# SSD branch: column sums of dA from four fp32r products of ones with a triangle times dA

## The chip, the cores and the metric

The kernel runs on one core of one Trainium2 chip. The metric is the device time of one execution in microseconds. Time before: 2544.89 us, the median of 3 runs (2540.96 to 2545.34). Engines: TensorE (PE), VectorE (DVE), ScalarE (ACT), GpSimd (POOL), SyncE (SP, which only issues transfers).

## The reference, cut to what matters

One layer of a streaming encoder: a modulated RMSNorm, an input projection, two mixers side by side (a Mamba-2 SSD scan and a forgetting attention), an output projection, a mixture of experts, a final norm. 2048 prompt rows and 64 sample rows are processed. The part touched is inside the SSD scan:

```
a_cum = jnp.cumsum(dA, axis=2)
seg = a_cum[:, :, :, None] - a_cum[:, :, None, :]
decay = jnp.exp(jnp.where(causal, seg, -jnp.inf))
cb = jnp.einsum('bctgn,bcsgn->bctsg', Cm, Bm)
y_diag = jnp.einsum('bctsg,bctsgh,bcsghp->bctghp', cb, decay, x)
```

For each of the 8 heads the kernel needs, on every partition s, the running sum of dA over all t as a row of 128 numbers. It takes tiles of 128 rows, so one tile is one chunk.

## The kernel before

The program runs in stages, each a block with a barrier behind it: modulation, the SSD branch (`ssd_branch`, about 45 to 485 us of the profile), the projection of q, k and v, attention, the output projection, the experts, the final norm. Only the SSD branch is touched.

In it 17 tiles of 128 rows (16 of the prompt, the last of the 64 sample rows) run through a software pipeline. Every engine has a function `step(i)` and executes its instructions in the order written. In `step(i)` the "front" works on tile i (its projection, its dt and dA) and the "back" on the tile before it (convolution, decay, outputs, state). A further `step(NT)` has a back alone.

TensorE in one step: `project(i, 0)` (24 products of 432 columns on fp32r halves: high, low), then waits for `dt_ready` and `st_ready`, the two small sums L436 and L437, a transpose L438, a wait for `conv_first`, and the column sums L442: per head one fp32 product with dA of that head spread over 128 columns as the stationary side and the triangle `c.tri` as the moving one, into `p_h` (8 products, shown as 16 passes). Then `project(i, 1)`, the transposes of `xbc` (L451, after `xbc_ready`, and L456) and C times B (L457, L458), `project(i, 2)`, the transposes of the next x (L413), the outputs L469 and L472, the new state's product L475, the transposes of `zx` (L485).

VectorE in one step: the convolution (L675, 18 instructions), L682 to L688, the decay's exponent `seg` from `p_h` (L691, after `at_done`), `xn` (L649), `xdt` (L700, after `xs_ready`), `mm` (L704), a chain of nine instructions of 16 columns for dt (L717 to L727), `lf`, `dt` and `dA` (L730 to L738, `dt_ready`), the modulated rows `h` (L656, from PSUM) and the low halves `ah_lo` (L662, two instructions, `h32` minus `h_hi`; ScalarE makes `h_hi` in L537 and L539), the output y (L746 to L754), the state (L758 to L771, `st_ready`).

ScalarE makes `xs` (L558) from the transposes L451. GpSimd has only two instructions a step: `yskip` (L629, after `xs_ready`) and `xw` (L633, after `xdt_ready` and `e_ready`).

Of the kernel before, what the change touches and what calls it, by code (L numbers as in the profile page):

```python
# [5 lines left out]
F32 = mybir.dt.float32  # L6
F32R = mybir.dt.float32r
# [3 lines left out]
ALU = mybir.AluOpType  # L11
AX = mybir.AxisListType

P = 128
# [6 lines left out]
NT = NT_P + 1  # L21
# [3 lines left out]
H = 8  # L25
# [20 lines left out]
LINE = 128  # L46
# [225 lines left out]
def ssd_branch(nc, c, a, weights, staged, qkv_weights):  # L272
# [6 lines left out]
    with ExitStack() as ctx:  # L279
        sb = lambda n, s, d=F32: ctx.enter_context(nc.sbuf_tensor(n, s, d, align_bytes=LINE))  # L280
        sem = stage_semaphores(nc, ctx, "a_")
        w_hi, w_lo = weights
        seg, mm = sb("seg", [P, H, P]), sb("mm", [P, H, P])
        conv, xbc = sb("conv", [P, NC, P]), sb("xbc", [P, NC, P])
        y, yskip = sb("y", [P, DS]), sb("yskip", [P, DS])
# [9 lines left out]
        dt, dA = sb("dt", [P, H]), sb("dA", [P, H])  # L295
        e_in, e_out = sb("e_in", [P, 3 * H]), sb("e_out", [P, 3 * H])
        xs, xdt, xw = sb("xs", [P, DS]), sb("xdt", [P, DS]), sb("xw", [P, DS])
        b_tok = sb("b_tok", [P, P])
        state, cdl = sb("state", [P, DS]), sb("cdl", [P, 4])
        ssm_rows, ssm0 = sb("ssm_rows", [P, 2, P]), sb("ssm0", [P, 2, P])  # L300
        pb = lambda n, w: ctx.enter_context(nc.psum_tensor(n, [P, w], F32))
# [17 lines left out]
            "ssm0_copied"))  # L319
        skip_ready, wb_loaded, conv_first = sem("skip_ready"), sem("wb_loaded"), sem("conv_first")  # L320
        qh_loaded = sem("qh_loaded")

        block = ctx.enter_context(nc.Block())
        LAST = NT - 1
# [80 lines left out]
        @block.tensor  # L405
        def _(pe):
            def turn_x(i, back):

                pe.wait_ge(xn_ready, i + 2)
                if back:  # L410
                    pe.wait_ge(seg_ready, i)
                for k in range(KD):
                    last = pe.transpose(p_h[:, k * P:(k + 1) * P], xn[:, k * P:(k + 1) * P], c.ident[:])  # L413
                last.then_inc(xT_done, 1)

            def project(i, g, back):
                if back:
                    pe.wait_ge(zx_ready, i * 3 - 2 + g)
                for k in range(KD):
                    if g == 0 and k % 4 == 0:  # L420
                        pe.wait_ge(hlo_ready, i * 2 + 1 + k // 4)
                    if isinstance(i, int) and i == 0 and g == 0:
                        pe.wait_ge(staged.split, k + 1)
                    cols = slice(g * GW, (g + 1) * GW)
                    last = product3(pe, p_zx[:, g * 512:g * 512 + GW], h_hi[:, k, :], h_lo[:, k, :], w_hi[:, k, cols], w_lo[:, k, cols],
                                    k == 0, k == KD - 1)
                last.then_inc(proj_done, 1)

            def step(i, nxt=True, front=True, back=True):
                if front:  # L430
                    project(i, 0, back)
                if back:

                    pe.wait_ge(dt_ready, i)
                    pe.wait_ge(st_ready, i)
                    pe.matmul(p_s[:, 0:H], c.tri[:], dA[:], start=True, stop=True)  # L436
                    pe.matmul(p_s[:, H:2 * H], c.ones[:], dA[:], start=True, stop=True)  # L437
                    pe.transpose(p_lft, lf[:], c.ident[:]).then_inc(s_done, 1)  # L438

                    pe.wait_ge(conv_first, i)  # L440
                    for hh in range(H):
                        last = pe.matmul(p_h[:, hh * P:(hh + 1) * P], dA[:, hh:hh + 1].to_broadcast([P, P]), c.tri[:],  # L442
                                         start=True, stop=True)
                    last.then_inc(at_done, 1)
                if front:
                    project(i, 1, back)
                if back:

                    pe.wait_ge(xbc_ready, i)
                    for q in range(4):  # L450
                        last = pe.transpose(p_xs[:, q * P:(q + 1) * P], xbc[:, q, :], c.ident[:])  # L451
                    last.then_inc(xs_T, 1)

                    pe.wait_ge(lft_ready, i)
                    pe.wait_ge(ein_step, i)
                    pe.transpose(p_y[:, 0:P], xbc[:, 4, :], c.ident[:])  # L456
                    pe.matmul(p_cb[1], xbc[NST:, 4, :], xbc[NST:, 5, :], start=True, stop=True)  # L457
                    pe.matmul(p_cb[0], xbc[0:NST, 4, :], xbc[0:NST, 5, :], start=True, stop=True).then_inc(btok_T, 1)  # L458
                if front:
                    project(i, 2, back)  # L460
                if nxt:
                    turn_x(i, back)
                if back:
                    pe.wait_ge(m_ready, i)
                    pe.wait_ge(xdt_ready, i)
                    pe.wait_ge(xs_ready, i)
                    for hh in range(H):
                        cols = slice(hh * HD, (hh + 1) * HD)
                        last = pe.matmul(p_xs[:, cols], mm[:, hh, :], xdt[:, cols], start=True, stop=True)  # L469
                    last.then_inc(yd_done, 1)  # L470
                    pe.wait_ge(btok_ready, i)
                    pe.matmul(p_y[:], xbc[:, 5, :], state[:], start=True, stop=True).then_inc(yo_done, 1)  # L472
                    pe.wait_ge(xw_ready, i)
                    pe.wait_ge(lft_ready, i)
                    pe.matmul(p_s[:], b_tok[:], xw[:], start=True, stop=True).then_inc(sm_done, 1)  # L475
                if front:

                    pe.wait_ge(zx_ready, i * 3 + 3)
                    if nxt:
                        pe.wait_ge(h32_act, i + 2)  # L480
                        pe.wait_ge(h32_dve, i + 2)
                    elif back:
                        pe.wait_ge(seg_ready, i)
                    for q in range(NC):
                        last = pe.transpose(p_h[:, q * P:(q + 1) * P], zx[:, DTF + DS + q * P:DTF + DS + (q + 1) * P], c.ident[:])  # L485
                    last.then_inc(xbc_T, 1)

            def ssm_out(tiles):
                pe.wait_ge(st_ready, tiles + 1)
                pe.wait_ge(y_ready, tiles + 1)  # L490
                for g in range(2):
                    for j in range(2):
                        at = (2 * g + j) * P
                        last = pe.transpose(p_y[:, at:at + P], state[:, at:at + P], c.ident[:])
                last.then_inc(ssm_T, 1)

            turn_x(-1, back=False)
            step(0, back=False)
            with pe.Fori(1, LAST - 1) as i:
                step(i)  # L500
            step(LAST - 1)
            step(LAST, nxt=False)
            ssm_out(LAST)
            pe.wait_ge(ssm_in, 64)
            for j in range(2):
                last = pe.transpose(p_xs[:, j * P:(j + 1) * P], ssm0[:, j, :], c.ident[:])
            last.then_inc(ssm0_T, 1)
            pe.wait_ge(ssm0_copied, 1)
            pe.wait_ge(ssm_copied, 1)
            step(NT, nxt=False, front=False)  # L510
            ssm_out(NT)
# [108 lines left out]
        @block.gpsimd  # L620
        def _(pool):
            heads = lambda t: t.rearrange("p (h d) -> p h d", d=HD)
            wide = lambda t: t.unsqueeze(2).to_broadcast([P, H, HD])

            def step(i):

                pool.wait_ge(xs_ready, i)
                pool.wait_ge(y_ready, i)
                pool.tensor_tensor(heads(yskip[:]), heads(xs[:]), wide(c.params[:, 3 * H:4 * H]), ALU.mult).then_inc(skip_ready, 1)  # L629
                pool.wait_ge(xdt_ready, i)  # L630
                pool.wait_ge(e_ready, i)
                pool.wait_ge(st_ready, i)
                pool.tensor_tensor(heads(xw[:]), heads(xdt[:]), wide(e_out[:, 2 * H:]), ALU.mult).then_inc(xw_ready, 1)  # L633

            with pool.Fori(1, NT + 1) as i:
                step(i)

        @block.vector
        def _(dve):
# [24 lines left out]
            def step(i, nxt=True, front=True, back=True, group=0):  # L664
# [42 lines left out]
                if front:  # L707
# [8 lines left out]
                    t = lambda s: t16[:, s, :]  # L716
# [19 lines left out]
                        rows = slice(0, DEC)  # L736
                    dve.tensor_copy(dt[rows, :], t(0)[rows, 0:H])
                    dve.tensor_tensor(dA[rows, :], t(0)[rows, 0:H], c.neg_a[rows, :], ALU.mult).then_inc(dt_ready, 1)  # L738
                if nxt:
                    modulate(i, group)  # L740
                if back:
# [29 lines left out]
                        last = dve.tensor_tensor(sv, sv, p_s[rows, g * 256:(g + 1) * 256], ALU.add)  # L771
                    last.then_inc(st_ready, 1)

            dve.memset(xraw[:, :, 0:CW - 1], 0.0).then_inc(conv_step, 1)
            dve.memset(state[:], 0.0).then_inc(st_ready, 1)
            dve.sem_inc(y_ready, 1)
# [1955 lines left out]
```

## Time and profile before

| | |
|---|---|
| median of 3 runs | 2544.89 us |
| the profiled execution | 2546.67 us, its span 2545.0 us, mean granted clock 0.94 |
| TensorE busy | 2270.0 us (89%) |
| VectorE busy | 1375.0 us (54%) |
| ScalarE busy | 980.8 us (39%) |
| GpSimd busy | 732.2 us (29%) |

The shares are means over stages with different limits. To cost a change in one stage, read that stage alone: first the busy time of each engine in a window, then one turn of the loop in the timeline, instruction by instruction. A row of the timeline is the start in us, the duration in us (of several instructions merged, from the first start to the last end), engine, line, operation, what it writes and reads, shapes and count; in brackets the idle time of the engine just before, and what ended it. Instructions of one engine overlap a little, so a start can lie before the end of the one ahead.

### The profile page before, as it was taken

To read this page: it belongs to the slowest core of one execution; us is meant where nothing else is said; L and a number is where in the kernel's file an instruction comes from. 1 tells how busy PE (TensorE), PEld (TensorE's weight loads), DVE (VectorE), ACT (ScalarE), POOL (GpSimd) and SP (SyncE) were. 2 spreads that over 40 slices of the span, in tenths; PEclk is the share of its full clock that TensorE was granted. 3 is DMA by queue.
4 is the path that set the end of the run, shared out by engine and by line. 5 is a ranking of instruction groups with operands and counts; after the bars stand their busy time and mean duration, and the time that the engine had idled before them with its cause. 6 is when DMAs were issued, how large, how long until landed. Compare 5 with 4: busy or idle time off the path is not lost. (4 is left out here: it accounts for less than half of the span.)

```text
span 2545.0 us, 35256 instructions
## 1 busy us (share of the span) xinstructions
PE 2270.0 (89%) x11464; PEld 1763.3 (69%) x11465; DVE 1375.0 (54%) x2803; ACT 980.8 (39%) x1730; POOL 732.2 (29%) x754
## 2 busy tenths in 40 slices
PE   4999999689999699999996999849999999999970
PEld 2899998467778556655654877638888888888850
DVE  2688888621110366666654677652345562435667
ACT  2566665311111145555555433221233451223533
POOL 0001111000000357777773012122323342223330
PEclk8999999799999789999997999969999999999985
DMA  6422221477763645555503644254567884557867
GB/s 221 180 78 87 73 80 57 160 238 252 262 211 112 150 110 105 107 106 104 106 13 125 199 150 133 96 207 92 181 195 244 286 286 118 152 141 237 278 205 280
DMA packets 191554, 408.40 MB, mean 160 GB/s; under 512 B 66490, under 2 KB 73960, under 8 KB 188032
## 3 DMA queue, kind: packets, MB, share of 16 engines
q1 hardware_dynamic: 153968, 272.98, 34.1%
q0 software_dynamic: 26704, 93.99, 13.6%
q10 hardware_dynamic: 10784, 40.18, 4.3%
q8 instruction: 54, 0.88, 0.1%
q14 instruction: 44, 0.36, 0.0%
HBM read 296.57 MB, written 110.53 MB: 160 GB/s over the span
## 5 line engine op out<-in xcount | busy, mean ns | idle before, releaser
L1400 POOL TENSOR_TENSOR c_acc<-c_acc,c_pr 128x512 f32<-128x512 f32 (+3 forms) x320 | 340.3, 1063 | 75.1 <-ACT c_pr L1522 34.3
L1522 ACT ACTIVATE c_pr<-c_ps,neg_f 128x512 f32<-128x512 f32 (+2 forms) x360 | 207.9, 595 | 162.3 <-PE c_ps L1466 155.6
L1552 DVE TENSOR_REDUCE c_mx<-c_pm 128x1 f32<-128x512 f32 (+3 forms) x304 | 178.9, 613 | 57.7 <-PE c_pm L1422 39.9
L257 PE MATMUL p_zx<-wa_hi,ah_hi 128*128 128x432 f32 x408 | 155.0, 380 | 11.3 <-DVE wa_lo L252 6.6
L1422 PE MATMUL c_pm<-c_km,c_q 66*128 66x512 f32 (+1 forms) x336 | 144.2, 445 | 22.7 <-DMA c_km<-f_k 16.3
L257 PE MATMUL x_pd<-x_d_hi,x_m_hi 128*128 128x512 f32 x344 | 141.0, 410 | 12.0 <-DVE x_m_lo L2514 12.0
L1475 PE MATMUL c_po<-c_pr,c_vv 128*64 128x512 f32 (+3 forms) x720 | 151.2, 522 | 0.0
L258 PE MATMUL p_zx<-wa_lo,ah_hi 128*128 128x432 f32 x408 | 149.2, 366 | 0.0
L259 PE MATMUL p_zx<-wa_hi,ah_lo 128*128 128x432 f32 x408 | 149.2, 366 | 0.0
L2427 ACT ACTIVATE x_sg<-x_pg 128x512 f32<-128x512 f32 x42 | 25.1, 599 | 317.4 <-PE x_pg L259 252.3
L629 POOL TENSOR_TENSOR yskip<-xs,params 128x512 f32<-128x512 f32 x17 | 26.4, 1552 | 416.8 <-ACT xs L558 416.8
L1460 PE MATMUL c_ps<-c_q,c_k 128*128 128x512 f32 (+2 forms) x360 | 136.6, 381 | 2.5 <-DMA c_vv<-in_cache_v_dram 2.5
L258 PE MATMUL x_pd<-x_d_lo,x_m_hi 128*128 128x512 f32 x344 | 137.2, 399 | 0.0
L259 PE MATMUL x_pd<-x_d_hi,x_m_lo 128*128 128x512 f32 x344 | 136.9, 398 | 0.0
L1466 PE MATMUL c_ps<-c_q,c_k 97*128 97x512 f32 (+2 forms) x360 | 136.3, 380 | 0.5 <-DVE c_q L1579 0.5
L257 PE MATMUL x_pu<-x_u_hi,x_x_hi 128*128 128x512 f32 x336 | 136.0, 405 | 0.0
L2302 POOL DMA_INDIRECT x<-x_out,x_dst x43 | 81.3, 1891 | 187.0 <-DVE x_out L2522 181.9
L257 PE MATMUL x_pg<-x_g_hi,x_x_hi 128*128 128x512 f32 x336 | 133.9, 399 | 1.0 <-DVE x_x_lo L2504 1.0
L258 PE MATMUL x_pg<-x_g_lo,x_x_hi 128*128 128x512 f32 x336 | 133.5, 397 | 0.0
L259 PE MATMUL x_pg<-x_g_hi,x_x_lo 128*128 128x512 f32 x336 | 133.4, 397 | 0.0
L259 PE MATMUL x_pu<-x_u_hi,x_x_lo 128*128 128x512 f32 x336 | 132.9, 396 | 0.0
L1185 DVE SCALAR_TENSOR_TENSOR b_lo<-b_pu,b_hi 128x512 fp32r<-128x512 f32 (+1 forms) x40 | 24.4, 611 | 200.5 <-ACT b_hi L1124 200.5
(394 smaller groups left out, 5705.0 us busy)
## 6 DMA issues: line engine op xcount, KB each, us to landing
x_raw_g<-in_w_gate_dram SPq DMA_DIRECT2D x32, 1024.0 KB, 7.3
x_raw_u<-in_w_up_dram SPq DMA_DIRECT2D x32, 1024.0 KB, 7.8
x_raw_d<-in_w_down_dram ACTq DMA_DIRECT2D x30, 1024.0 KB, 8.2
b_wa<-in_w_ada_dram POOLq DMA_DIRECT2D x16, 1024.0 KB, 6.7
c_k<-k_hi SPq DMA_DIRECT2D x14, 672.0 KB, 13.9
h_hi<-ah_hi SPq DMA_DIRECT2D x17, 512.0 KB, 2.6
h_lo<-ah_lo SPq DMA_DIRECT2D x17, 512.0 KB, 3.4
d_mix<-mix SPq DMA_DIRECT2D x17, 512.0 KB
```

Of the source, the lines that this page charges most:

```text
L257: pe.matmul(out, a_hi, b_hi, start=start, stop=False)
L258: pe.matmul(out, a_hi, b_lo, start=False, stop=False)
L259: return pe.matmul(out, a_lo, b_hi, start=False, stop=stop)
L629: pool.tensor_tensor(heads(yskip[:]), heads(xs[:]), wide(c.params[:, 3 * H:4 * H]), ALU.mult).then_inc(skip_ready, 1)
L1400: pool.tensor_tensor(acc[:, ci % 2, cols], acc[:, ci % 2, cols], pr[:, i % RING, cols], ALU.add).then_inc(acc_done, 1)
L1422: last = pe.matmul(p_m[x % 2][:, 0:w * P], q2[0:KR, s, u["tile"] * P:(u["tile"] + 1) * P], km[:, s, kc], start=True, stop=not masked)
L1460: pe.matmul(out[:, cols], k1[:, s, kc], q1[:, s, qc], start=True, stop=False)
L1466: pe.matmul(out[:, cols], k2[0:ROW + 1, s, kc], q2[0:ROW + 1, s, qc], start=False, stop=True).then_inc(s_done, 1)
L1475: pe.matmul(p_o[ci % 2][half * HD:(half + 1) * HD, cols], vv[:, it["h"] % 2, it["key"], :], pr[:, i % RING, cols], start=it["kb"] < 2, sto ...
L1522: act.activation(pr[:, n % RING, cols], p_s[n % NPS][:, cols], ACT.Exp, bias=c.neg_f[:, it["h"], it["key"]:it["key"] + 1]).then_inc(exp_do ...
L1552: dve.tensor_reduce(mx[:, u % 2, pc["slot"]:pc["slot"] + 1], src, AX.X, ALU.max).then_inc(mx_done, 1)
L2302: nc.gpsimd.indirect_dma_start(out=c.x2, out_offset=bass.IndirectOffsetOnAxis(ap=dst[:, 0:1], axis=0), in_=out[:], in_offset=None, compute ...
```

## The change

Before the loop a tile of ones in fp32r is made. VectorE splits `dA` into a high part (rounded to fp32r) and a low part (what is left), in `dA_hl`. GpSimd multiplies each of them by the triangle for all 8 heads at once: `steps_hi` and `steps_lo`, [128, 8, 128]. TensorE then sums over the partitions with ones as the stationary side: for each half of the heads one product with `steps_hi` and one with `steps_lo`, 512 columns each, added up in PSUM. `steps_hi` and `steps_lo` lie in the same memory as `seg` and `mm`, so GpSimd waits for `m_ready` (seg has been read) ahead of the one and for `yd_done` (mm has been read) ahead of the other.

```diff
+        with (nc.sbuf_tensor("steps_hi", [P, H, P], F32R, align_bytes=LINE) as steps_hi,
+              nc.sbuf_tensor("steps_lo", [P, H, P], F32R, align_bytes=LINE) as steps_lo):
+            pass
         seg, mm = sb("seg", [P, H, P]), sb("mm", [P, H, P])
...
@@ TensorE, step @@
                     pe.wait_ge(conv_first, i)
-                    for hh in range(H):
-                        last = pe.matmul(p_h[:, hh * P:(hh + 1) * P], dA[:, hh:hh + 1].to_broadcast([P, P]), c.tri[:],
-                                         start=True, stop=True)
+                    pe.wait_ge(steps_ready, i)
+                    for half in range(2):
+                        out, hs = p_h[:, half * 512:half * 512 + 512], slice(4 * half, 4 * half + 4)
+                        pe.matmul(out, ones_r[:], steps_hi[:, hs, :], start=True, stop=False)
+                        last = pe.matmul(out, ones_r[:], steps_lo[:, hs, :], start=False, stop=True)
                     last.then_inc(at_done, 1)
...
@@ GpSimd @@
+            over = lambda t: t.unsqueeze(2).to_broadcast([P, H, P])
+            tri = c.tri[:].unsqueeze(1).to_broadcast([P, H, P])
+
+            def step(i, first=False):
+
+                pool.wait_ge(dlo_ready, i)
+                if not first:
+                    pool.wait_ge(m_ready, i * 1 - 1)
+                pool.tensor_tensor(steps_hi[:], tri, over(dA_hl[:, 0, :].bitcast(F32)), ALU.mult)
+                if not first:
+                    pool.wait_ge(yd_done, i * 1 - 1)
+                pool.tensor_tensor(steps_lo[:], tri, over(dA_hl[:, 1, :].bitcast(F32)), ALU.mult).then_inc(steps_ready, 1)
                 pool.wait_ge(xs_ready, i)
...
@@ VectorE, step, behind dA @@
+                    dve.wait_ge(dt_ready, i + 1)
+                    if back:
+                        dve.wait_ge(steps_ready, i)
+                    dve.tensor_copy(dA_hl[:, 0, :], dA[:]).then_inc(dhi_ready, 1)
+                    dve.wait_ge(dhi_ready, i + 1)
+                    dve.tensor_tensor(dA_hl[:, 1, :], dA[:], dA_hl[:, 0, :].bitcast(F32), ALU.subtract).then_inc(dlo_ready, 1)
```

Left out: the allocation of `ones_r` and `dA_hl`, four semaphores, TensorE's one wait for the ones, VectorE's copy that makes them, and the first call of GpSimd's `step(1, first=True)` ahead of its loop.

## Rows read from the trace of the kernel before

**Rows 1.** Window view: stretch, then busy us (count) by engine, clock, DMA, GB/s.

```profile
105.00:465.00 360.00, 351.32 (x2098) 319.05 (x2096) 306.19 (x990) 225.60 (x461) 38.37 (x30) 0.98 0.23 83
```

**Rows 2.** Timeline, VectorE, one turn of the SSD loop.

```profile
258.11 0.69 DVE L700 TENSOR_TENSOR xdt<-xs,dt 128x512 f32<-128x512 f32 x1
259.41 0.69 DVE L704 TENSOR_TENSOR mm<-seg,p_s 128x512 f32<-128x512 f32 x1 [0.61 <-ACT seg L564]
...
260.61 0.17 DVE L717 TENSOR_TENSOR t<-zx,params 128x16 f32<-128x16 f32 x1
260.81 0.17 DVE L718 TENSOR_TENSOR t<-t,sign 128x16 f32<-128x16 f32 x1
...
263.14 0.16 DVE L738 TENSOR_TENSOR dA<-t,neg_a 128x8 f32<-128x8 f32 x1
263.83 1.37 DVE L656 TENSOR_SCALAR h<-p_h,mod_t 128x128 f32<-128x128 f32 x4 [0.54 <-PE p_h L413]
266.00 1.29 DVE L662 TENSOR_TENSOR ah_lo<-h,ah_hi 128x512 fp32r<-128x512 f32 x2 [0.80 <-ACT ah_hi L537]
...
285.72 0.16 DVE L738 TENSOR_TENSOR dA<-t,neg_a 128x8 f32<-128x8 f32 x1
```

**Rows 3.** Timeline, TensorE, around the column sums and the transposes of xbc.

```profile
250.29 1.95 PE L442 MATMUL p_h<-tri,dA 128*128 128x128 f32 x16
252.00 0.44 PE L257 MATMUL p_zx<-wa_hi,ah_hi 128*128 128x432 f32 x1
...
256.79 0.60 PE L451 MATMUL p_xs<-ident,xbc 128*128 128x128 f32 x4
```

**Rows 4.** Timeline, ScalarE, the same turn.

```profile
257.43 0.60 ACT L558 ACTIVATE xs<-p_xs 128x512 f32<-128x512 f32 x1
```

**Rows 5.** Timeline, GpSimd, from 256 to 273 us.

```profile
258.11 1.59 POOL L629 TENSOR_TENSOR yskip<-xs,params 128x512 f32<-128x512 f32 x1 [20.00 <-ACT xs L558]
259.65 1.04 POOL L633 TENSOR_TENSOR xw<-xdt,e_out 128x512 f32<-128x512 f32 x1
```

**Rows 6.** Timeline, TensorE, products of 512 fp32r columns in the next stage.

```profile
801.00 0.39 PE L259 MATMUL b_pv<-wb_hi,b_h_lo 128*128 128x512 f32 x1
...
801.92 0.39 PE L257 MATMUL b_pv<-wb_hi,b_h_hi 128*128 128x512 f32 x1
```

**Rows 7.** Timeline, GpSimd and VectorE, the turn of tile 15 of the SSD loop.

```profile
420.27 1.12 POOL L629 TENSOR_TENSOR yskip<-xs,params 128x512 f32<-128x512 f32 x1 [24.06 <-ACT xs L558]
...
420.42 1.53 DVE L700 TENSOR_TENSOR xdt<-xs,dt 128x512 f32<-128x512 f32 x1
```

**Rows 8.** Timeline, GpSimd and VectorE, in attention; in the last row VectorE was first.

```profile
993.28 1.29 POOL L1400 TENSOR_TENSOR c_acc<-c_acc,c_pr 128x512 f32<-128x512 f32 x1
...
993.56 1.56 DVE L1564 TENSOR_TENSOR c_dg<-ident,c_nm 128x512 fp32r<-128x512 f32 x1
...
913.46 0.69 DVE L1564 TENSOR_TENSOR c_dg<-ident,c_nm 128x512 fp32r<-128x512 f32 x1
```

**Rows 9.** Timeline, VectorE and GpSimd, in the experts.

```profile
1806.94 4.49 DVE L2510 TENSOR_TENSOR x_d_lo<-x_raw_d,x_d_hi 128x2048 fp32r<-128x2048 f32 x2 [1.28 <-ACT x_d_hi L2410]
...
1807.54 1.74 POOL L2287 COPY x_wg<-slots 128x2 int32 x1
```

**Rows 10.** Groups by form, stretches of attention: busy us, mean ns, idle us before.

```profile
L1579 DVE CAST c_q<-c_px 1x512 fp32r<-1x512 f32 x29 | 20.2, 697 | 1.5 <-PE c_px L1438 0.7
...
L1400 POOL TENSOR_TENSOR c_acc<-c_acc,c_pr 128x128 f32<-128x128 f32 x64 | 31.7, 496 | 12.9 <-ACT c_pr L1522 4.0
```

**Rows 11.** Timeline, TensorE's wait for xbc of tile 15, and the window after it.

```profile
418.01 0.66 PE L451 MATMUL p_xs<-ident,xbc 128*128 128x128 f32 x4 [2.95 <-ACT xbc L552]
...
419.70:423.10 3.40, 3.40 (x11) 3.13 (x10) 3.40 (x6) 2.14 (x6) 2.17 (x2) 0.51 0.00 0
```

**Rows 12.** Timeline, VectorE, the last tile with a front.

```profile
448.67 0.15 DVE L738 TENSOR_TENSOR dA<-t,neg_a 64x8 f32<-64x8 f32 x1
...
452.36 0.69 DVE L751 TENSOR_TENSOR y<-y,yskip 128x512 f32<-128x512 f32 x1
```

More of the change, by code:

```diff
@@ L298, in ssd_branch @@
         b_tok = sb("b_tok", [P, P])
+        ones_r, dA_hl = sb("ones_r", [P, P], F32R), sb("dA_hl", [P, 2, H], F32R)
         state, cdl = sb("state", [P, DS]), sb("cdl", [P, 4])
@@ L321, in ssd_branch @@
         qh_loaded = sem("qh_loaded")
+        onesr_ready, dhi_ready, dlo_ready, steps_ready = map(sem, ("onesr_ready", "dhi_ready", "dlo_ready", "steps_ready"))
         block = ctx.enter_context(nc.Block())
@@ L498, in _ @@
             step(0, back=False)
+            pe.wait_ge(onesr_ready, 1)
             with pe.Fori(1, LAST - 1) as i:
@@ L623, in _ @@
             wide = lambda t: t.unsqueeze(2).to_broadcast([P, H, HD])
-            def step(i):
+            over = lambda t: t.unsqueeze(2).to_broadcast([P, H, P])
[8 more added lines that the diff above has]
+                pool.tensor_tensor(steps_lo[:], tri, over(dA_hl[:, 1, :].bitcast(F32)), ALU.mult).then_inc(steps_ready, 1)
                 pool.wait_ge(xs_ready, i)
@@ L633, in step @@
                 pool.tensor_tensor(heads(xw[:]), heads(xdt[:]), wide(e_out[:, 2 * H:]), ALU.mult).then_inc(xw_ready, 1)
-            with pool.Fori(1, NT + 1) as i:
+            step(1, first=True)
+            with pool.Fori(2, NT + 1) as i:
                 step(i)
@@ L772, in step @@
                     last.then_inc(st_ready, 1)
+            dve.tensor_copy(ones_r[:], c.ones[:]).then_inc(onesr_ready, 1)
             dve.memset(xraw[:, :, 0:CW - 1], 0.0).then_inc(conv_step, 1)
```

## The prediction

> **What bounds the kernel now.** I read the views in this order: the busy time by window, then the timeline of one turn of the SSD loop for each engine, then the places elsewhere where a GpSimd `tensor_tensor` and a VectorE instruction meet. Nothing outside the SSD stage is touched, so the question is the length of that stage.
>
> The window view shows TensorE busy 351.32 of 360 us, VectorE 306.19, GpSimd 38.37 [rows 1]. TensorE sets the pace. One turn lasts 285.72 - 263.14 = 22.58 us, from one `dA` to the next [rows 2]. But VectorE is close behind: in that turn it idles only where a bracket says so, 0.61 us for ScalarE's `seg`, 0.54 us for TensorE's transposes before `h`, 0.80 us for ScalarE's `ah_hi` before `ah_lo` [rows 2]. So a turn has some two microseconds of play on VectorE, and anything that makes VectorE wait longer than that is seen in full.
>
> **What the change removes.** The 16 passes of L442 start at 250.29 and the next product at 252.00: 1.71 us of TensorE [rows 3]. The four products of 512 columns on fp32r operands cost what such products cost elsewhere: five starts in a row from 801.00 to 801.92, so 0.92 us for four [rows 6]. Gain on TensorE 0.79 us a turn; alone it could take a turn to 21.79 us, and no more.
>
> **What it adds on VectorE.** Two instructions of 8 columns behind `dA`, each waiting for the one before: such dependent ones follow each other every 0.20 us (260.61, 260.81) [rows 2]. `dA` starts at 263.14, so the high part starts at 263.35, the low part at 263.56 and is there at 263.73. L656 then starts at about 263.70 against 263.83 before, because TensorE now hands over its transposes earlier. So these two are hidden by the 0.54 us wait. The copy of ones, once, and four more semaphores are taken at nothing (cover: the load of the weights ahead of the loop; 0.5 us if uncovered).
>
> **What it adds on GpSimd.** Two multiplications of 128x1024. No row shows one. Nearest: `xw`, also with one operand spread along its columns, 1.04 us for 512 columns [rows 5]; the 128-column form of c_acc takes 0.496 us [rows 10]. With some 0.2 us of fixed cost, 2 x 1.04 - 0.2 = 1.9 us. Ends: 1.8 us, and 2.33 us if it goes like c_acc, whose form without spread operands takes 1.29 us for 512 [rows 8] (2 x 1.29 - 0.25). I take S = 1.9, since `xw` has the same kind of operands. The Trainium skill, page GPSIMD Engine Reference, section Elementwise — side-by-side cycle accounting, gives 4497 ns for a `tensor_tensor` of 2048 fp32 columns, about 2.25 us for 1024 by halving; with that estimate the sum below would come out some 10 us higher; the row of `xw` speaks for less.
>
> As work this is hidden: GpSimd is idle from 260.69 until the next `xs` 20 us on [rows 5], and TensorE needs the result only in front of the next L442, at 250.29 + 22.58 = 272.87.
>
> **What it does to VectorE.** Here is the step that decides. Two rows show that a VectorE instruction with two operands in SBUF and a GpSimd `tensor_tensor` exclude each other, for the whole instruction of whoever came first. In attention, c_acc starts at 993.28 for 1.29 us; `c_dg` starts at 993.56 and takes 1.56 us; where VectorE came first the same form takes 0.69. It ends 0.55 us after GpSimd does [rows 8]. In this very stage, `yskip` starts at 420.27, ahead of `xdt` at 420.42, and `xdt` takes 1.53 us instead of 0.69 [rows 7, 2]. The other way round, when both start at 258.11, `yskip` takes 1.59 us [rows 5] instead of 1.12 [rows 7]. VectorE instructions that read PSUM are not held: `c_q` (L1579) takes its 697 ns all through the stretch of attention in which c_acc keeps GpSimd at work [rows 10]. The page SBUF — State Buffer of the Trainium skill, section SBUF: two separate sides, states this as a lock held for a full instruction; it speaks against this change, and both traced meetings agree. Who is next when both wait, it does not say; the rows of the experts do in part: a small GpSimd copy started at 1807.54 is done at 1809.28, just when the first of two adjoining VectorE subtractions (from 1806.94, 4.49 us for both, so over at about 1809.2) has ended, not after the second [rows 9]. So GpSimd gets in between two adjoining VectorE instructions.
>
> Walk through a turn, in the clock of the old one. GpSimd starts `steps_hi` at 263.81 and holds until 265.71. L656 reads PSUM, is free, ends at 265.07. The first L662 (`h32` and `h_hi`, both SBUF) could start at 266.00 - 0.79 = 265.21 by its other input, waits until 265.71 and ends 0.55 later, 266.26. Meanwhile `steps_lo` (its `yd_done` is long past) has queued, 0.15 us behind `steps_hi`, so it gets the ports at 266.26; 0.14 us of its start-up is already behind it, and it ends at 268.02. The second L662 is queued behind that: it ends at 268.57. Before, both were done at 267.29 [rows 2]. That is +1.28 us for everything behind it on VectorE: y, the state, the convolution, the next turn. In general 2S - 2.52. Conv and y instructions come after 268.57 and meet no GpSimd work; GpSimd's waits for `m_ready` and `yd_done` hold nothing else up.
>
> A second, smaller meeting. `xs` starts at 257.43 [rows 4], 0.04 us after TensorE's transposes L451 (256.79, 0.60 us) [rows 3]. TensorE is early now, so `xs` comes earlier and `yskip` gets ahead of `xdt`, as at 420.27 [rows 7]. `xdt` then loses 0.84 us, of which the 0.61 us wait behind it [rows 2] hides most: 0.2 us. Bounds 0 and 0.84.
>
> **Sum.** 15 turns in which VectorE prepares another tile (tiles 1 to 15): 15 x (1.28 + 0.2) = 22.2 us. The first turn is ahead of the steady state and gains TensorE's 0.8 us. The last tile has no L662; there the part `dA` is ready near 448.8, the builds would hold the ports until 453.28, and L751, due at 452.36, ends at 453.83 instead of 453.05 [rows 12]: +0.8. Together +22.2 us: profiled 2546.67 + 22.2 = 2568.9, and the median of the runs is 1.8 us lower than the profiled execution, 2544.89 + 22.2 = 2567.1. The turn becomes 24.06 us, TensorE works 21.79 of it and waits 2.3 us, at L435 for `st_ready`, which VectorE gives with L771, behind all of that.
>
> **The rivals.**
> - *The clock falls too* (0.14). The wait of 2.95 us in front of TensorE at 418.01 is followed by a stretch of 3.4 us at a granted 0.51 [rows 11], the 1.2 GHz level. For: 2.3 us of waiting once a turn is near it. Against: it is shorter, and TensorE has those 2.3 us to lose (3.4 us at half speed lose 1.7). What it delays is L451 and so `xs`; an estimate of 0.6 us a turn, 15 x 0.6 = 9 us: 2576.
> - *VectorE keeps the ports for both halves of L662* (0.10). Then L662 ends at 265.71 + 0.55 + 0.65 = 266.91, `steps_lo` at 268.67, L751 waits a little: -0.1 + 0.2 a turn. About 2546, no change. Against it stand rows 9, for it only that the two instructions adjoin.
> - *The ports are not held for long* (0.10), the case on the other side. If a build in which one operand is a single number per row for 128 columns holds the ports only in part, L662 runs as early as its inputs allow: `h` at 265.07, the halves at 265.9 and 266.55, 0.74 us sooner than before. 15 x 0.74 + 0.8 = 12 us faster, 2533; more than TensorE's 0.79 a turn is not to be had. It decides from S = (2.52 - 0.2) / 2 = 1.16 us downward. `yskip` and `xw` have such an operand, and `yskip` held `xdt` up all the same [rows 7], so it is unlikely.
> - *More is held* (0.06): L656 too, or y's first instruction. With L656 cut into by `steps_lo`, L662 ends near 270.3, 3 us a turn: 2590. [rows 10] speak against it for PSUM operands.
> - That the four products don't save 0.79 us changes nothing: TensorE has 2.3 us to spare in the forecast.
>
> **How the numbers follow.** Forecast 0.60: 2567, with its own range 2556 to 2582 (S = 2.33 gives 15 x 2.34 = 35 us, so 2580; S = 1.8 without the second meeting gives 16 us, so 2561; some room below for a partial hold). With the clock case up to 2588, and down to 2545 so that the case of no change is in: some 84% lies inside, the faster case and the worst lie outside. About 0.2%, or 5 us, is what a measurement of this kernel tells from no change. Slower 0.60 + 0.14 + 0.06 = 0.80, same 0.10, faster 0.10.
>
> **What the profile after would show.** The turn, from one `dA` to the next: 24.1 us (22.0 in the faster case, 22.6 in the same). L662 no longer a pair of 1.29 us: the first held till `steps_hi` ends, the second some 2.3 us long. The builds 1.9 and, with the wait for the ports, some 2.3 us. TensorE idle 2.3 us a turn ahead of L436, released by L771, granted clock near 1. `yskip` at 1.1 us and `xdt` at 1.5. What would make it wrong: L662 still 0.65 us each beside a build, or builds under 1.2 us.

## The result, and the profile after

The changed kernel takes 2573.08 us (median of 4 runs, 2566.62 to 2576.36); the kernel before, run beside it, takes 2543.05. The ratio is 1.0112 [1.0095, 1.0129] (95% interval in brackets, here and below): slower by 1.1%. The profiled execution took 2576.36 us with a span of 2574.7, so the spans differ by 29.7 us. Forecast was +22.2. The turns below are read from one profiled execution of each kernel.

The page after, first its span, then busy time by engine:

```profile
span 2574.7 us, 34931 instructions
...
PE 2276.9 (88%) x11260; PEld 1754.9 (68%) x11261; DVE 1417.0 (55%) x2838; ACT 978.8 (38%) x1730; POOL 794.5 (31%) x788
```

GpSimd has 62 us more than before, VectorE 42. The window view of the loop after (columns as in [rows 1]):

```profile
105.00:423.00 318.00, 298.14 (x1617) 262.84 (x1615) 288.04 (x840) 188.53 (x391) 82.74 (x52) 0.96 0.20 74
```

TensorE, which had been busy 98% of its window [rows 1], is busy 94% here. What it waited for in the same stretch (engine, what it waited for, us in total, times, longest) is nearly all the state that VectorE makes:

```profile
PE p_s L441 <- DVE state L796: 17.7, 13, 2.1
...
PE p_zx L257 <- DVE ah_lo L681: 2.2, 6, 0.4
```

Now one turn on VectorE, from one `dA` (274.26) to the next (300.31); L719, L675, L681, L771 and L757 were L700, L656, L662, L746 and L738 in [rows 2]:

```profile
269.09 1.53 DVE L719 TENSOR_TENSOR xdt<-xs,dt 128x512 f32<-128x512 f32 x1
...
274.26 0.16 DVE L757 TENSOR_TENSOR dA<-t,neg_a 128x8 f32<-128x8 f32 x1
274.46 0.17 DVE L761 CAST dA_hl<-dA 128x8 fp32r<-128x8 f32 x1
274.67 0.17 DVE L763 TENSOR_TENSOR dA_hl<-dA,dA_hl 128x8 fp32r<-128x8 f32 x1
274.77 1.37 DVE L675 TENSOR_SCALAR h<-p_h,mod_t 128x128 f32<-128x128 f32 x4
276.06 3.68 DVE L681 TENSOR_TENSOR ah_lo<-h,ah_hi 128x512 fp32r<-128x512 f32 x2
279.66 0.68 DVE L771 TENSOR_TENSOR y<-p_y,e_out 128x512 f32<-128x512 f32 x1
...
300.31 0.16 DVE L757 TENSOR_TENSOR dA<-t,neg_a 128x8 f32<-128x8 f32 x1
```

and the same turn on GpSimd:

```profile
268.86 1.22 POOL L647 TENSOR_TENSOR yskip<-xs,params 128x512 f32<-128x512 f32 x1 [14.32 <-ACT xs L566]
270.71 1.04 POOL L651 TENSOR_TENSOR xw<-xdt,e_out 128x512 f32<-128x512 f32 x1 [0.63 <-DVE xdt L719]
274.99 1.90 POOL L641 TENSOR_TENSOR steps_hi<-tri,dA_hl 128x1024 fp32r<-128x1024 f32 x1 [3.24 <-DVE dA_hl L763]
276.85 2.35 POOL L644 TENSOR_TENSOR steps_lo<-tri,dA_hl 128x1024 fp32r<-128x1024 f32 x1
```

Read the two together. The first half of L681 ends some 0.5 us behind `steps_hi` (276.89), the second some 0.5 us behind `steps_lo` (279.20). The pair that took 1.29 us now takes 3.68, although it no longer waits for ScalarE in this turn. The time that VectorE is held counts as busy time of the held instruction. From `dA` to the start of y it is 5.40 us now (274.26 to 279.66). Before it was 4.07, since y started at 267.21, and `dA` at 263.14 [rows 2]:

```profile
267.21 0.68 DVE L746 TENSOR_TENSOR y<-p_y,e_out 128x512 f32<-128x512 f32 x1
```

The rest of the turn in the same way: from y to `xdt` 13.48 us in both kernels, from `xdt` to the next `dA` 5.03 before and 5.17 now. 4.07 + 13.48 + 5.03 = 22.58, and 5.40 + 13.48 + 5.17 = 24.05.

The turn is not the same all along. Differences of the starts of successive `dA`, first from the second to the fifteenth, then the turns to the last two:

```
before   22.58 or 22.59, thirteen times                                       sum 293.62   then 26.83, 23.19
after    24.22 24.04 24.05 24.51 24.19 24.50 24.20 26.05 24.20 24.52 24.20 26.07 24.20   sum 318.94   then 28.28, 23.76
```

The shortest turns, 24.04 and 24.05, are the forecast's 24.06. The first, 24.22, lies before any fall of the clock in this loop; the other longer ones come with the clock. The window view at a wait of TensorE and of the 6.8 us behind it:

```profile
282.60:284.60 2.00, 0.00 (x0) 0.00 (x0) 1.87 (x6) 1.90 (x2) 0.00 (x0) 1.00 0.39 133
...
284.60:291.40 6.80, 6.71 (x21) 6.03 (x22) 6.70 (x28) 1.63 (x2) 0.00 (x0) 0.50 0.38 154
```

and in TensorE's timeline the ends of two such waits, this one and the one a turn earlier:

```profile
260.64 0.36 PE L441 MATMUL p_s<-dA,tri 128*128 128x8 f32 x2 [0.51 <-DVE state L796]
...
284.69 0.57 PE L441 MATMUL p_s<-dA,tri 128*128 128x8 f32 x2 [2.09 <-DVE state L796]
```

Six times in the loop (from 189.1, 236.8, 284.6, 335.8, 383.6 and 434.8 us) the granted clock goes to half, the 1.2 GHz level: four times for 3.4 us, twice for 6.8. Each time TensorE had just waited 2.09 us for the state. (A seventh fall, from 445.1 us, has its counterpart in the kernel before [rows 11].) Not every such wait is followed by a fall: those that end at 139.19 and 163.24 us (2.08 and 2.09) are not, the next six of that length are. Behind such a stretch the transposes L458 come late, and `xs` with them, as ScalarE's timeline shows after the stretch from 236.8:

```profile
244.36 0.60 ACT L566 ACTIVATE xs<-p_xs 128x512 f32<-128x512 f32 x1 [0.72 <-PE p_xs L458]
```

`xs` is then too late for `yskip` to get ahead: `xdt` takes 0.69 us in these turns. In the turn after, `ah_hi` is late, both builds go ahead of L681 (2.17 and 0.68 us), and from `dA` to y it is 5.55 us instead of 5.40: that is the turn of 24.20. TensorE, itself behind, has less to wait for (0.51 us at 260.64), the clock holds, and the next wait is 2.1 us again. So from 189 us on it falls every second turn here.

### The profile page after: what moved, and what is told of

Read it like the earlier page. It is cut to its first block and busy times, and to the rows that moved or that the text cites. A ratio compares the mean times of both kernels' runs of the same rounds, so it can differ in the third digit from the quotient of the medians.

```text
span 2574.7 us, 34931 instructions
## 1 busy us (share of the span) xinstructions
PE 2276.9 (88%) x11260; PEld 1754.9 (68%) x11261; DVE 1417.0 (55%) x2838; ACT 978.8 (38%) x1730; POOL 794.5 (31%) x788
## 5 line engine op out<-in xcount | busy, mean ns | idle before, releaser
L257 PE MATMUL b_pu<-b_h_hi,wb_hi 128*128 128x512 f32 (+1 forms) x320 | 121.7, 380 | 12.4 <-DVE wb_lo_early L1184 11.6
```

The lines of the kernel that those rows point to most:

```text
L257: pe.matmul(out, a_hi, b_hi, start=start, stop=False)
```

## The experiments

Theory: GpSimd's two builds and VectorE's `ah_lo` exclude each other for whole instructions, and that alone takes the turn from 21.8 to 24.1 us. Rivals: the new products are to blame and not the builds; any GpSimd work slows VectorE, whatever it does; the clock makes the turn and not only the excess over 24.05. The first four kernels shared a chip and their runs of the kernel before, the last three another.

### The products kept, nothing built

```diff
-                        pe.matmul(out, ones_r[:], steps_hi[:, hs, :], start=True, stop=False)
-                        last = pe.matmul(out, ones_r[:], steps_lo[:, hs, :], start=False, stop=True)
+                        pe.matmul(out, near, far, start=True, stop=False)
+                        last = pe.matmul(out, near, far, start=False, stop=True)
...
-                pool.tensor_tensor(steps_hi[:], tri, over(dA_hl[:, 0, :].bitcast(F32)), ALU.mult)
...
-                pool.tensor_tensor(steps_lo[:], tri, over(dA_hl[:, 1, :].bitcast(F32)), ALU.mult).then_inc(steps_ready, 1)
+                pool.sem_inc(steps_ready, 1)
```

Left out: how `near` and `far`, two constant parts of `ones_r`, are made. The decay isn't the reference's here.

> GpSimd builds nothing; the four products run on two constant tiles instead (so the decay is not the reference's). Everything else of the change stays: the split of dA on VectorE, the four products, the semaphores. Port theory: L662 is a pair of about 1.3 us again and starts sooner, since TensorE's transposes come 0.8 us earlier; a turn of about 22.0 us (21.84 plus 0.2 for xdt behind yskip) against 22.58 before and 24.05 to 24.5 changed; about 10 us faster than before, ratio 0.996. Rival, that the loss comes from the instructions put on VectorE or from the order on TensorE: a turn of 23 us or more, slower than before.

Twelve turns of 21.83 us; about 22.0 was expected. VectorE's pair, in the timeline:

```profile
258.40 1.47 DVE L677 TENSOR_TENSOR ah_lo<-h,ah_hi 128x512 fp32r<-128x512 f32 x2
...
273.27 1.53 DVE L715 TENSOR_TENSOR xdt<-xs,dt 128x512 f32<-128x512 f32 x1
```

Each half takes its bare 0.69 us. TensorE doesn't wait at the sums: the builds are the whole loss, and without them the products give the 0.75 us a turn (22.58 to 21.83) that they were to give. `xdt` is at 1.53 here as well, so that meeting with `yskip` belongs to the early `xs`, not to the builds.

The expected total, a ratio of 0.996, was missed, and the total is no measure of the turns. It is 1.0035 [1.0019, 1.005] of before (2557.04 and 2546.58 us), though its SSD stage is shorter: the next stage's first product starts at 478.4 us, 11 us earlier than before. With a wrong decay the rows reach other experts. The groups of the experts, before and in this kernel, show one block of work more (x43 for x42):

```profile
L2427 ACT ACTIVATE x_sg<-x_pg 128x512 f32<-128x512 f32 x42 | 25.1, 599 | 317.4 <-PE x_pg L259 252.3
```

```profile
L2450 ACT ACTIVATE x_sg<-x_pg 128x512 f32<-128x512 f32 x43 | 25.8, 599 | 326.7 <-PE x_pg L259 261.6
```

From the first to the last product into `x_pg` it is 752.5 us before and 769.4 here. Behind the SSD stage this profile is 25.8 us longer in all; what the other 9 us are was not looked into. So of this kernel and of the third only turns are read.

### The old products, both builds kept

```diff
-                    for half in range(2):
-                        out, hs = p_h[:, half * 512:half * 512 + 512], slice(4 * half, 4 * half + 4)
-                        pe.matmul(out, ones_r[:], steps_hi[:, hs, :], start=True, stop=False)
-                        last = pe.matmul(out, ones_r[:], steps_lo[:, hs, :], start=False, stop=True)
+                    for hh in range(H):
+                        last = pe.matmul(p_h[:, hh * P:(hh + 1) * P], dA[:, hh:hh + 1].to_broadcast([P, P]), c.tri[:],
+                                         start=True, stop=True)
```

> The builds are made as in the change, but TensorE runs the eight old fp32 products from dA and doesn't read them (the result is the reference's). Port theory: VectorE sets the turn, so the products don't matter: L662 as a pair of 3.7 us, a turn of 24.0 us. TensorE's wait ahead of the small sums is 1.3 us instead of 2.1, so the granted clock should fall seldom or never and the turns of 24.5 and 26 us go: about 22 us slower than before instead of 30, ratio 1.009. Rival, that the loss lies with the four products (they wait, or read memory slowly): a turn of 22.6 us, no change.

2573.83 us (4 runs), ratio 1.0098 [1.0081, 1.0115]. Twelve turns of 24.20, where 24.0 was expected. The new products are worth nothing once the builds run, since TensorE only waits less with the old ones: 0.51 us at the sums (1.3 was expected) and 0.60 us more for `ah_lo`. The clock is at full speed from 75 to 440 us.

```profile
285.58 0.36 PE L441 MATMUL p_s<-dA,tri 128*128 128x8 f32 x2 [0.51 <-DVE state L795]
```

That separates the two: a turn of 24.2 us with the builds and no fall of the clock. The profiled total doesn't follow the turns, though: they sum to 4.3 us less than in the changed kernel, and the spans are equal (2574.7). The pair is shaped otherwise than in the changed kernel:

```profile
277.63 3.00 DVE L680 TENSOR_TENSOR ah_lo<-h,ah_hi 128x512 fp32r<-128x512 f32 x2 [0.75 <-ACT ah_hi L544]
```

```profile
275.74 1.90 POOL L640 TENSOR_TENSOR steps_hi<-tri,dA_hl 128x1024 fp32r<-128x1024 f32 x1 [3.24 <-DVE dA_hl L762]
277.59 1.90 POOL L643 TENSOR_TENSOR steps_lo<-tri,dA_hl 128x1024 fp32r<-128x1024 f32 x1
```

`ah_hi` is ready only when `steps_hi` ends, `steps_lo` starts first and takes its bare 1.90 us, and both halves come behind the two builds; the pair ends (280.63) some 5 us behind `dA_hl`, as in the changed kernel. Whoever is held, the sum is nearly the same: from `dA` to y 5.55 us here and 5.40 there, which is the difference between turns of 24.20 and 24.05.

### The builds as memsets of the same tiles, twice over

```diff
-                pool.tensor_tensor(steps_hi[:], tri, over(dA_hl[:, 0, :].bitcast(F32)), ALU.mult)
...
+                for n, t in enumerate((steps_hi, steps_lo, steps_hi, steps_lo)):
...
+                    pool.memset(t[:].bitcast(F32), -100.0).then_inc(filled, 1)
```

> In place of the two builds GpSimd fills the same tiles with a constant, four memsets of 128x1024 one after the other (about 0.9 us each, so some 4 us in all, at the same place; the decay is not the reference's). They read nothing. If any GpSimd instruction holds the ports: L662 is held, the pair takes 2 us or more, it ends about 0.5 us later than before, turn near 23.1 us. If only those that read SBUF do: L662 is 0.65 us each, turn about 22.0 us, like the kernel without builds.

GpSimd fills the two tiles with a constant, so the decay isn't the reference's. Twelve turns of 21.83 (one execution; total not read, see above). VectorE's pair stands right among them and isn't held (0.69 us each half):

```profile
256.65 1.47 DVE L686 TENSOR_TENSOR ah_lo<-h,ah_hi 128x512 fp32r<-128x512 f32 x2
```

```profile
256.20 0.95 POOL L647 MEMSET steps_hi<- 128x1024 f32 x1 [3.86 <-PE p_xs L477]
257.31 0.96 POOL L647 MEMSET steps_lo<- 128x1024 f32 x1 [0.15 <-POOL steps_hi L647]
```

So neither writing these tiles nor GpSimd being at work holds VectorE; every GpSimd instruction that held it in these runs reads SBUF, and these memsets don't. By the page SBUF — State Buffer of the Trainium skill, section SBUF: two separate sides, the lock of a VectorE instruction with two SBUF inputs arises only against such an instruction; this trace agrees.

### The low build kept out from between the two halves

```diff
+                if not last:
+                    pool.wait_ge(hlo_ready, i * 2 + 2)
                 pool.tensor_tensor(steps_lo[:], tri, over(dA_hl[:, 1, :].bitcast(F32)), ALU.mult).then_inc(steps_ready, 1)
```

> One wait more on GpSimd: the low build starts only when both halves of L662 are done (for the last tile as before). Nothing is left out. Port theory: the high build fits beside L656, which reads PSUM; L662 ends 0.4 us earlier than before; the low build runs beside the first two instructions of y, which read PSUM, and holds the third (L776) by some 0.5 us: turn 22.7 to 22.9 us, 2 to 5 us slower than before, ratio 1.001. If GpSimd work slows VectorE wherever it stands (a share of bandwidth and no lock): turn stays at 24 us, ratio 1.010.

2551.14 us (10 runs), ratio 1.0022 [1.0009, 1.0034]; twelve turns of 22.82, inside the 22.7 to 22.9 expected. One wait on GpSimd takes back 1.2 us or more a turn. `steps_lo` has the same length and the same operands, it only starts when both halves are done:

```profile
265.55 1.99 DVE L684 TENSOR_TENSOR ah_lo<-h,ah_hi 128x512 fp32r<-128x512 f32 x2
...
268.89 1.17 DVE L779 TENSOR_TENSOR y<-y,yskip 128x512 f32<-128x512 f32 x1
```

```profile
264.49 1.90 POOL L641 TENSOR_TENSOR steps_hi<-tri,dA_hl 128x1024 fp32r<-128x1024 f32 x1 [3.23 <-DVE dA_hl L766]
267.62 1.90 POOL L646 TENSOR_TENSOR steps_lo<-tri,dA_hl 128x1024 fp32r<-128x1024 f32 x1 [1.23 <-DVE ah_lo L684]
```

The next VectorE instruction with both operands in SBUF (`yskip` added to y, L779) is held for 0.5 us in its stead. The two y instructions ahead of it read PSUM and pass freely (0.68 and 0.69 us, as before).

### Every meeting laid where VectorE reads PSUM

```diff
-                pool.wait_ge(dlo_ready, i)
+                pool.wait_ge(dhi_ready, i)
...
+                if not last:
+                    pool.wait_ge(hlo_ready, i * 2 + 2)
+                low(slice(0, 4))
+                if not first:
+                    pool.wait_ge(st_step, i * 2 - 2)
+                low(slice(4, 8)).then_inc(steps_ready, 1)
-                pool.wait_ge(xs_ready, i)
+                pool.wait_ge(xdt_ready, i)
```

`steps_hi` starts with the high part alone, the low build is cut in two, one beside the y instructions and one beside the state's, which read PSUM, and `yskip` comes behind `xdt`.

> The builds are spread over stretches in which VectorE reads PSUM: the high build starts already when the high part of dA is there (beside L656), the low build is cut into two of 128x512, the first behind both halves of L662 (beside the first two instructions of y), the second behind the state's multiplication (beside the state's addition), and yskip waits for xdt, so it can't get ahead of it. Nothing is left out. Port theory, from the turn of 22.82 us with the low build behind L662: 0.2 off for the earlier start, 0.48 off since y's third instruction is free, 0.15 off for xdt, up to 0.15 on for the convolution's start: a turn of 22.1 to 22.2 us against 22.58 before, some 6 us faster than before, ratio 0.9975. If what GpSimd costs VectorE depends on its amount and not on its place: 22.8 us or more, no gain.

2539.8 us (6 runs) against 2550.49 for the kernel before on that chip: 0.996 [0.9944, 0.9975], faster than both kernels. Twelve turns of 22.17, as expected (22.1 to 22.2).

```profile
263.18 1.78 DVE L691 TENSOR_TENSOR ah_lo<-h,ah_hi 128x512 fp32r<-128x512 f32 x2
...
266.31 0.69 DVE L786 TENSOR_TENSOR y<-y,yskip 128x512 f32<-128x512 f32 x1
...
278.37 0.68 DVE L729 TENSOR_TENSOR xdt<-xs,dt 128x512 f32<-128x512 f32 x1
```

```profile
265.04 1.04 POOL L636 TENSOR_TENSOR steps_lo<-tri,dA_hl 128x512 fp32r<-128x512 f32 x1 [1.23 <-DVE ah_lo L691]
...
268.96 1.04 POOL L636 TENSOR_TENSOR steps_lo<-tri,dA_hl 128x512 fp32r<-128x512 f32 x1 [2.88 <-DVE state L799]
```

What is left is `steps_hi` in front of the first half (1.78 us for the pair) and some 0.2 us of waiting on TensorE a turn, and of the 0.75 us a turn 0.41 arrive. The expected number has a piece of luck: the 0.15 us from `xdt` did not come (from `xdt` to `dA` it is 5.20 us, 5.17 in the changed kernel), and the 0.15 us that the convolution might have lost did not either. 12 x 0.41 = 5 us, and the spans (2539.4, and 2545.0 for the profile of the kernel before, which was not run beside it) differ by 5.6. The medians on this kernel's chip differ by 10.7 us; where the other 5 lie the two traces don't show.

### Only `yskip` behind `xdt`

```diff
-                pool.wait_ge(xs_ready, i)
+                pool.wait_ge(xdt_ready, i)
```

> The changed kernel with one thing different: GpSimd starts yskip when xdt is done, not when xs is. Nothing is left out. Theory: xdt is 0.69 us in every turn instead of 1.53, and the product with seg behind it starts 0.15 us sooner, since ScalarE's exponential hides the rest: the ordinary turn 23.9 us instead of 24.05. Rival: if all of xdt's 0.84 us were on the path, 23.2 us.

2574.72 us (one execution). This expectation missed: ordinary turns are 24.07, not 23.9. Nor are they 23.2, as the rival has it.

```profile
270.57 0.69 DVE L719 TENSOR_TENSOR xdt<-xs,dt 128x512 f32<-128x512 f32 x1
...
272.80 0.62 DVE L736 TENSOR_TENSOR t<-zx,params 128x16 f32<-128x16 f32 x1
...
275.77 0.16 DVE L757 TENSOR_TENSOR dA<-t,neg_a 128x8 f32<-128x8 f32 x1
```

```profile
271.34 1.05 POOL L647 TENSOR_TENSOR yskip<-xs,params 128x512 f32<-128x512 f32 x1 [15.31 <-DVE xdt L719]
272.34 1.04 POOL L651 TENSOR_TENSOR xw<-xdt,e_out 128x512 f32<-128x512 f32 x1
```

`xdt` is back at 0.69, but `xw` now runs until 273.38 and holds the first instruction of the small chain (L736, 16 columns), so that it takes 0.62 us instead of 0.17. From the start of `xdt` to `dA` it is 5.20 us here and 5.17 in the changed kernel. The meeting was moved, not removed.

This trace also bears on the clock. TensorE waits for the state as in the changed kernel (in the stretch from 130 to 423 us):

```profile
PE p_s L441 <- DVE state L796: 22.2, 12, 2.1
```

Ten of these twelve and one more, at 431.4 us, are 2.11 to 2.14 us long. Only two of the eleven, those that end at 237.34 and 286.19, are followed by a fall (3.4 us each); nine are not. The thirteen turns sum to 314.60 us instead of 318.94, so how much the clock takes isn't settled by the length of the wait.

### Columns to fill TensorE's wait

```diff
+                    for _ in range(14 if front else 0):
+                        pe.matmul(p_zx[:, GW:512], w_hi[:, 0, 0:P], w_hi[:, 0, 0:512 - GW], start=True, stop=True)
```

Fourteen products of 80 columns, between the waits for `dt_ready` and for `st_ready`, into columns of a bank that nobody reads.

> The changed kernel with 14 more products of 80 columns on TensorE in front of its wait for the state, into columns that nobody reads; nothing is left out. They fill the wait of 2.1 us. Theory (the clock case): the granted clock stays at 1 through the loop, the turns of 24.5 and 26.05 us go, and all turns are 24.05 to 24.2 us: 5 us faster than the changed kernel, ratio to the kernel before 1.0095. Rival, that the longer turns have another cause: turns of 24.5 and 26 us stay, ratio 1.0115.

The wait shrinks to about 0.57 us. Expected was a full clock through the whole loop; there is one fall still, of 3.4 us from 161.4, behind a wait of 0.56 us. From 165 to 415 us the clock is at 1.00:

```profile
279.59 1.65 PE L441 MATMUL p_zx<-wa_hi 128*128 128x80 f32 x14
...
281.81 0.39 PE L443 MATMUL p_s<-dA,tri 128*128 128x8 f32 x2 [0.57 <-DVE state L798]
```

```profile
165.00:415.00 250.00, 245.01 (x1441) 221.59 (x1440) 234.40 (x677) 150.66 (x313) 66.73 (x42) 1.00 0.20 74
```

The thirteen turns sum to 313.54 us instead of 318.94, the last eight of them all 24.05. So 24.05 is the turn that VectorE sets, and filling the wait gives back 5.4 us of what the clock took in the profiled execution of the changed kernel. The total doesn't resolve it: 2574.51 us (4 runs), ratio 1.0108 [1.0086, 1.0129], which holds both the 1.0095 expected and the rival's 1.0115. In this profile, which was not taken beside the changed kernel's, the next stage starts 6.5 us earlier than in the changed kernel's (511.6 and 518.0), but the span is only 2.9 us shorter (2571.8). The stages behind, with the same code, take 2053.8 to 2060.2 us in the profiles of the kernels that compute the reference's values, a spread as large as this effect.

## Why the prediction was right, and where it was off

**TensorE's gain.** Forecast 0.92 us for the four products, a turn of 21.79 without the builds. They start at 261.10 and the next product at 262.11, 1.01 us; the turn was 21.83 where nothing is built. Right within 0.1 us.

**VectorE's two small instructions.** Hidden, as forecast: 0.17 us each, L675 starts 0.51 us behind `dA` (0.69 before).

**The builds.** S = 1.9: measured 1897 ns on average over 13, in the group of the loop. The estimate from the Trainium skill, page GPSIMD Engine Reference, section Elementwise — side-by-side cycle accounting, 2.25 us, is too high here.

```profile
L641 POOL TENSOR_TENSOR steps_hi<-tri,dA_hl 128x1024 fp32r<-128x1024 f32 x13 | 24.7, 1897 | 41.9 <-DVE dA_hl L763 41.9
L644 POOL TENSOR_TENSOR steps_lo<-tri,dA_hl 128x1024 fp32r<-128x1024 f32 x13 | 27.8, 2139 | 0.0
...
L681 DVE TENSOR_TENSOR ah_lo<-h,ah_hi 128x512 fp32r<-128x512 f32 x26 | 42.4, 1670 | 4.8 <-ACT ah_hi L545 4.8
```

**The exclusion.** Both halves held, `steps_lo` let in between them: right, with its size. Forecast +1.28 for everything behind the pair; from `dA` to the start of y it is 5.40 against 4.07, +1.33. That GpSimd gets in between was read from [rows 9]; the kernel that keeps it out gets the time back. Not foreseen was that TensorE's lead varies: where `ah_hi` comes late, both builds go first (3.00 us for the pair with the old products), and the end is 0.15 us later.

**`xdt` behind `yskip`.** Right as to the meeting (1.53 and 1.22 us), except behind a stretch at half clock, where `xdt` is first. Forecast 0.2 us; from `xdt` to `dA` it is 5.17 against 5.03, +0.14. With `yskip` moved behind `xdt` another meeting took its place, so no run shows what its absence alone is worth.

**The turn.** Forecast 24.06, found 24.04 or 24.05 in the steady state without the clock: +1.33 and +0.14 on 22.58. TensorE's wait forecast 2.3 us, found 2.1.

**The clock** is the term that the forecast put at nothing. It was given as a rival at 0.14, on the grounds that 2.3 us is less than the 2.95 us of [rows 11] and that TensorE had room for it. The first ground was wrong: six of the eight waits of 2.1 us were followed by a fall (in the run with `yskip` behind `xdt` two of eleven). The second held in part: a fall cost 0.5 us if it lasted 3.4 us and 2.0 if 6.8 (turns of 24.5 and 26.05), and 0.15 in the turn behind it, and because the next wait was short it came only every second turn. Rival: 15 x 0.6 = 9 us; measured 6.1 in the thirteen turns, of which the filler gives back 5.4. The forecast case and this rival are therefore both true in part.

**The sum.** Of the 29.7 us between the spans 25.3 lie in the thirteen turns: 13 x 24.05 is 19.0 more than before (forecast 13 x 1.48 = 19.2), the first turn has 0.2, and 6.1 are in and behind the falls of the clock. The remaining 4.3 us are -0.5 up to the second `dA`, +1.45 and +0.57 in the last two turns, +1.7 from the last `dA` to the next stage (40.73 to 42.47 us) and +1.1 in the rest of the program; 3.0 had been forecast for them. What the 1.1 us are was not looked into. So of the 7.5 us by which the spans grew more than forecast, 6.1 are the clock and the others are spread. Forecast 2567 and measured 2573.08 are 6 us apart, since the kernel before came out 1.8 us lower too (2543.05 for 2544.89). The forecast's own range, 2556 to 2582, holds the result with room for either case; that the time fits is thus less evidence than the turn, the pair and the two increments, which were each foretold within 0.1 us.

## What to carry to other kernels

Before work goes to an idle GpSimd, look at what VectorE does in the same microseconds: a GpSimd instruction that reads SBUF and a VectorE one with two SBUF operands exclude each other here: the one that comes second ends its own work only some 0.5 us (512 columns) behind the end of the first, and its waiting stands in the profile as busy time. The same builds cost 1.5 us a turn where they met VectorE's `ah_lo` and let 0.4 us be gained where they met instructions that read PSUM, so the place in the order, cut fine enough to fit, decides more than the work. And an engine that gains time which another then makes it wait can lose its clock on top; here that took 6.1 us of the thirteen turns in one profile and some 1.4 in that of nearly the same kernel, with `yskip` behind `xdt`.

## What was not expected of the hardware

GpSimd gets in between two adjoining VectorE instructions (pairs of 1.38 and 2.38 us), in every turn in which its own instruction was due while the first of them ran. A memset of 128x1024 by GpSimd (0.95 us) holds nothing. A VectorE instruction as small as 16 columns is held too (0.17 to 0.62 us). And the granted clock fell behind six of eight waits of 2.08 to 2.09 us, behind two of eleven of 2.11 to 2.14 in another kernel, behind none of 0.51 and once behind one of 0.56, with stretches at half of 3.4 or 6.8 us behind waits of the same length; what decides whether it falls, and for how long, stays open.
